# Two of VectorE's five solve steps moved ahead of other vector work

### What does this kernel compute?

```python
def mla_kv_rows(p_mla, pos, kv_norm_g, kn_rope_g):
    c = rmsnorm(p_mla[..., Q_LORA:Q_LORA + KV_LORA], kv_norm_g)
    kr = rope(rmsnorm(p_mla[..., Q_LORA + KV_LORA:MLA_COLS], kn_rope_g), pos)   # the rotary key
    return c, kr

# rwkv_inputs: the keys' modifications
    kk = heads((k * k_k).astype(jnp.float32))
    kk = kk / jnp.maximum(jnp.sqrt(jnp.sum(kk * kk, axis=-1, keepdims=True)), 1e-12)
    k_eff = k.astype(jnp.float32) * (1.0 + (a - 1.0) * k_a.astype(jnp.float32))

def wkv_scan(s0, r, w, k, v, kk, a):
    def step(S, inp):
        r_t, w_t, k_t, v_t, kk_t, a_t = inp
        sa = jnp.einsum('bhvk,bhk->bhv', S, -kk_t)
        S = (S * w_t[:, :, None, :] + sa[..., None] * (kk_t * a_t)[:, :, None, :]
             + v_t[..., None] * k_t[:, :, None, :])
        return S, jnp.einsum('bhvk,bhk->bhv', S, r_t)
```

### What does the change do?

In VectorE's loop `rope_key(f)` now stands behind `level_t(t, 1)` instead of ahead of it, and `key_mods(f)` behind `level_t(t, 4)`. What is computed, the loops of the other engines, and all waits and buffers stay the same.

```diff
@@ -1717,9 +1717,9 @@
             lats(f)
             level_d(t, 0)
             sample_scores(t, 1)
-            rope_key(f)
             level_t(t, 1)
             sample_scores(t, 2)
+            rope_key(f)
             mix_lora(f)
             level_d(t, 1)
             sample_scores(t, 3)
@@ -1736,9 +1736,9 @@
             qk_sums(f)
             level_d(t, 3)
             sample_scores(t, 7)
-            key_mods(f)
             level_t(t, 4)
             sample_scores(t, 8)
+            key_mods(f)
             keys(f)
             queries(f)
             sample_setup(t)
```

### What did one profiled run look like?

The page is one execution under the profiler, slowest core; times in us unless marked ns, Lnnn a source line. Parts: engine busy times, 40 slices in busy tenths (PEclk is TensorE's granted clock), DMA queues, the critical chain, the costliest instruction groups (busy, mean ns, idle before and its releaser), DMA issues. The chain is left out here.

```text
span 1928.9 us, 34297 instructions
## 1 busy us (share of the span) xinstructions
PE 1812.8 (94%) x14597; PEld 1353.1 (70%) x14597; DVE 1011.0 (52%) x1746; ACT 368.5 (19%) x918; POOL 690.5 (36%) x495
## 2 busy tenths in 40 slices
PE   4999999999998896999999899999999999899998
PEld 3566666666665664555556688888888888688887
DVE  1777777778767785455343543444334334414422
ACT  2332332333233221333400201110000110000000
POOL 2564464464454453444520022222221120543522
PEclk8999999999998897999999999999999999999999
DMA  8343143243232004210040211111111111233331
GB/s 333 115 149 101 56 154 101 64 146 102 70 129 56 24 13 110 95 45 1 1 188 12 90 44 44 44 44 44 44 44 44 44 44 53 90 124 108 126 98 64
DMA packets 70761, 157.12 MB, mean 81 GB/s; under 512 B 19273, under 2 KB 47769, under 8 KB 66514
## 3 DMA queue, kind: packets, MB, share of 16 engines
q1 hardware_dynamic: 66722, 114.23, 18.4%
q10 hardware_dynamic: 3888, 40.70, 5.9%
HBM read 126.80 MB, written 20.44 MB: 76 GB/s over the span
## 5 line engine op out<-in xcount | busy, mean ns | idle before, releaser
L2304 PE MATMUL psum<-mixT,wA 128*128 128x264 f32 x1408 | 337.3, 388 | 1.9 <-DVE rb L2546 1.5
L412 PE MATMUL psum<-wsl,xt 128*128 128x368 f32 (+1 forms) x1156 | 290.8, 458 | 12.9 <-DMA wsl<-in_w_in 9.7
L2304 PEld LDWEIGHTS psum<-mixT,wA 128*128 128x128 f32 x1408 | 268.4, 191 | 48.6 <-DVE rb L2546 1.7
L2304 PE MATMUL psum<-u_sum,wA 128*128 128x264 f32 x1232 | 297.4, 386 | 0.5 <-DVE u_sum L2529 0.5
L2304 PEld LDWEIGHTS psum<-u_sum,wA 128*128 128x128 f32 x1232 | 234.4, 190 | 41.0 <-issue 0.9
L412 PEld LDWEIGHTS psum<-wsl,xt 128*128 128x128 f32 (+1 forms) x1156 | 155.4, 173 | 96.4 <-issue 21.2
L2459 POOL TENSOR_TENSOR wA<-wA 128x512 f32<-128x512 f32 x22 | 29.0, 1316 | 427.2 <-DMA wA<-in_w_gate 229.1
L2304 PE MATMUL psum<-hid,wA 128*128 128x264 f32 x528 | 121.5, 386 | 2.1 <-DVE hid L2597 1.5
L2304 PEld LDWEIGHTS psum<-hid,wA 128*128 128x128 f32 x528 | 100.2, 190 | 19.9 <-issue 2.8
L2304 PE MATMUL psum<-mixT,u_sum 128*128 128x264 f32 x352 | 82.9, 393 | 9.4 <-POOL u_sum L2478 9.2
L2472 POOL TENSOR_TENSOR u_sum<-wA 128x1280 f32<-128x1280 f32 x8 | 25.1, 3140 | 184.0 <-DMA wA<-in_w_down 184.0
(11 more groups left out here) (363 smaller groups left out, 2933.1 us busy)
## 6 DMA issues: line engine op xcount, KB each, us to landing
wsl<-in_w_in ACTq DMA_DIRECT2D x27, 1472.0 KB, 6.9
wA<-in_w_down SPq DMA_DIRECT2D x32, 704.0 KB, 4.1
wA<-in_w_gate SPq DMA_DIRECT2D x22, 512.0 KB, 4.3
wA<-in_w_up SPq DMA_DIRECT2D x22, 512.0 KB, 4.4
mixed<-proj SPq DMA_DIRECT2D x8, 784.0 KB
xt<-in_x_tiles SPq DMA_DIRECT2D x9, 512.0 KB, 4.1
wsl<-in_w_in SPq DMA_DIRECT2D x3, 1472.0 KB, 13.2
out_y<-hid SPq DMA_DIRECT2D x1, 4224.0 KB, 12.0
```

Of the source, the lines that this page charges most:

```text
L412: return pe.matmul(out, lhsT, rhs, start=start, stop=stop)
L2304: ins = pe.matmul(pb[bank][:, 0:NW], left(k), right(k), start=first and k == 0, stop=k == depth - 1, skip_group_check=not first)
```

### How fast was the old version?

| what | value |
|---|---|
| time, median of 3 runs | 1930.74 us |
| profiled execution: time, span | 1930.67 us, 1928.9 us |
| granted TensorE clock, mean of the span | 0.977 |
| busy share of the span: TensorE matmul, VectorE, ScalarE, GpSimd | 94%, 52%, 19%, 36% |
| VectorE's `T1h` pass (L1574), 45 of them from 99.0 to 696.0 us | 691 ns each |
| TensorE waited for `T1h`, between 90 and 640 us | 18.0 us in 17 waits, the longest 2.0 us |
| TensorE waited for the end of the queries' rotation (L1516), same stretch | 3.6 us in 7 waits, the longest 0.8 us |

### Faster or slower?

The edit hardly moved the run time (+0.37%).

The kernel after takes 1937.24 us (median of 7 runs, 1931.06 to 1939.12) against 1930.44 us before on the same chip (7 runs, 1924.91 to 1933.16). The ratio is 1.0037, with a 95% interval of 1.0022 to 1.0051: slower by about 7 us.

The account below looks back on a forecast made before the run. The prediction took TensorE's idle time as the bound: a gain of 6.8 us and a loss of 7.8 us sum to +1.0 us. With some room for a missed rotation slot it expected 1932.5 us, range 1927 to 1940.

Parts of the forecast that it names:

- only idle time of TensorE counts: Where the change acts, TensorE is nearly always busy in a fixed order, so only its idle time was said to count.
- a forecast gain of 6.8 us: Second level: T1h ready before TensorE wants it, saving 0.80 us a tile, 6.8 us in eight tiles; rotary key little cost.
- a forecast loss of 7.8 us: Fifth level: queries' rotation ends later, costing 1.2 us in six tiles and 0.3 us in two, 7.8 us in all.
- The chain: Fifth level: VectorE waits about 1.4 us, keys' modifications and GpSimd's products move 2.1 us, rotation ends near 427.0 us.
- the net delay of a tile: Turning the queries: TensorE some 1.2 us later than before, with the gained 0.80 us already spent.
- the last but one tile: One of the last two tiles, without the two large GpSimd passes: a loss of 0.3 us each was reckoned.
- VectorE's steps sit out GpSimd's passes: Rotary key's 32-column steps last up to 1.29 us behind GpSimd's large passes; the queries' rotation steps slip through behind passes too.
- no change: Whole kernel: a time within 0.2% of before, given a chance of 0.50.
- The way named for a slower outcome: Rotation's first step misses its gap between GpSimd passes in six tiles, about 1.1 us each: about 1939 us; slower had 0.33.

### Why was the prediction right and wrong?

**The main cause.** The kernel is slower because, in the fifth level, VectorE goes to `T1h` 1.46 us before TensorE's product for it is ready. It stands still, the keys' modifications come late, GpSimd's products that wait for them come late, and the queries' rotation, whose steps sit out GpSimd's passes, ends late. TensorE waits 2.43 us for the queries instead of 0.47 us, in six tiles, and saves only 0.80 us in front. In the profiles the tiles in which TensorE's clock stays at its full level lose 1.1 us by this from the fourth level on, and those in which a stretch at the lower level follows the wait lose 2.7 us. With this move alone (the rotary key left where it was) the kernel took 1943.54 us against 1930.15 us before, 13.4 us slower. With the other move alone it took 1921.76 us, 8.4 us faster. With the idle time filled by the first two of the four steps of the keys' modifications, the kernel with both moves took 1924.41 us against 1937.24 us.

**What bounds the kernel.** The prediction said that only idle time of TensorE counts, since it runs in a fixed order and is nearly always busy. Right as far as it goes: where the clock was equal, the waits and the tile lengths moved together. But TensorE's busy time counts too when its clock falls.

**The second level: a forecast gain of 6.8 us.** The prediction said that moving `T1h` ahead of the rotary key removes a wait of 0.80 us per tile at almost no price. Alone the move measured 8.4 us by the medians, but its loop in the profile became only 3.9 us shorter. So the size held roughly, partly by luck, for two steps of the reasoning missed. It read the wait off one tile; over the tiles 1 to 7 before, it was 1.61, 1.55, 1.62, 0.80, 2.03, 0.79 and 1.22 us, and tile 0 had none. And it overlooked a price: VectorE idles 0.76 us for the product here too, and TensorE then waits 0.8 to 1.4 us for the low-rank inputs in four or five tiles, 4.4 us in sum; tile 0 pays this and saves nothing. The rest of the 8.4 us is not placed. The rotary key hardly got cheaper by moving either: two of its steps still took 1.27 and 1.01 us beside GpSimd's passes, and the whole took 3.4 us against 3.6.

**The fifth level: a forecast loss of 7.8 us.** The prediction said that VectorE waits for the product, that GpSimd's products and with them the rotation end late, and that TensorE loses 1.2 us a tile by it. The chain was told as it happened, and its terms came out close: VectorE's wait 1.4 us (measured 1.46), the net delay of a tile 1.2 us (1.1 in the tiles at full clock), 0.3 us in the last but one tile (0.29). The term that was missing is TensorE's clock. The longer wait is followed in some tiles by a stretch with a mean granted clock of 0.58 to 0.69, which adds 1.6 us: twice in the profiled execution of the changed kernel, three times in that of the kernel with this move alone. Without them tiles 0 to 6 of the changed kernel would be 3.4 us longer than before (6.6 less 2 x 1.6), where the forecast's terms give +1.9 for these seven tiles (7.5 less 5.6). The difference is the second level, which gained 3.4 us there instead of 5.6. Tile 7 is left out: it is 1.7 us shorter, but also ran at a higher mean clock (0.80 against 0.78).

The Trainium skill, page "TensorE: Matmul & The Clock Gate", section "Why this matters for your kernels", advises against idle gaps of TensorE between bursts of matmuls if the clock is not to drop to half. The runs agree in kind. They add that a wait of 2.43 us can already be followed by the lower clock, in two of six tiles of the changed kernel and in three of six with the fifth level's move alone. What decides in which tile it falls is not shown.

**GpSimd's passes.** The prediction took from the rows that VectorE's steps sit out GpSimd's passes. Right, and tried: with both moves, and GpSimd's two 1024-column passes put behind its two 512-column ones, the last two rotation steps took 1.01 and 1.31 us instead of 1.86 and 1.94 us, and the wait fell from 2.43 to 0.96 us. Steps that read one input from PSUM, the memory that TensorE writes, are not held: those of the queries' scaling took 0.42 and 0.29 us beside 512-column passes. The Trainium skill says the same: "Trainium Architecture — The Big Picture", section "What this means for kernel authors", calls the port pair that VectorE and GpSimd share an exclusive lock, and "GPSIMD Engine Reference", section "Specifications", names VectorE instructions with two SBUF inputs (SBUF is the on-chip working memory) as those that contend. Not every GpSimd operation held them here: beside a power over 24 columns that took 4.17 us from 412.03 us in the kernel before, two such VectorE steps, at 413.78 and 414.50 us, took their usual 0.69 us.

**The sum and the chances.** The forecast was +2 us with "no change" likeliest. The measured +6.8 us lies inside the range of 1927 to 1940 us, but on the side that was given 0.33, clear of 0.2%. The way named for a slower outcome, the rotation's first step missing its gap between two GpSimd passes, did not occur: that step ran in 0.42 us at 423.05, ahead of the pass that starts at 423.27. The step that failed is the fifth level's loss, sized at 7.8 us and measured at 13.4 us alone, for want of a price on a longer wait beyond its own length.

**What stays open.** How often the clock drops in the executions without a trace of the loop is not shown. Their mean granted clock is lower with the fifth level's move: 0.971 to 0.977 with a median of 0.973 in seven runs of the changed kernel, 0.971 to 0.974 in four runs with this move alone, against 0.972 to 0.979 with a median of 0.977 in 25 runs of the kernel before. An estimate from these means, (1 - mean clock) x time, puts the cost of the lower clock at up to 52 us in the changed kernel and 44 us before (each mean is known to 0.001, or 2 us). So the lower clock can account for as much as the whole loss of 7 us. This is an argument from means, not a proof.

Nor is all of this move's loss of 13.4 us placed. In the profile of the kernel with this move alone the loop grew by 7.1 us, and the work behind the loop, where nothing was changed, took 3.5 us more. TensorE's clock was lower there in places: 0.86 and 0.90 in two stretches of 50 us that had 0.93 before, though 0.97 against 0.93 in a third. Why it differs there is not shown. That execution, 1941.43 us, is the shortest of its four.

### What carries over to other kernels?

Before an operation is put ahead of others on an in-order engine, compare the time at which its input is ready with the time at which the engine would reach it: if the input comes later, everything behind inherits the difference. Put only as much work behind it as leaves the wait filled; here two of four steps turned a loss of 7 us into a gain of 6. Then measure each move alone: here the one move whose wait was mostly there to be saved gained 8.4 us by itself, more than both together in any form that was run. In these profiles a saved wait gave back its length at most, while a longer wait of TensorE sometimes cost 1.6 us more than its length, through the clock. And where VectorE and GpSimd alternate in SBUF, what a delayed step costs is set by the lengths of the passes next to it.

### What did the runs show of the hardware?

TensorE waits of one length, 2.43 us, at the same place of the same loop were followed by the lower clock in some tiles and not in others. The price was 1.6 us each time, two thirds of the wait itself. Waits of 0.47 us at that place (the kernel before, and with the second level's move alone) and of 0.95 us (with GpSimd's order changed) were followed by it in none of the six tiles of each kernel. With both moves made and the first two of the four key steps left ahead of `T1h`, the same happened once behind a wait of 1.76 us, in tile 0: the mean granted clock of the following 4 us was 0.68 (windows view of that kernel):

```profile
112.80:114.50 1.70, 0.01 (x1) 0.00 (x0) 1.44 (x5) 1.08 (x4) 0.00 (x0) 1.00 0.42 80
114.50:118.50 4.00, 3.93 (x40) 1.90 (x41) 3.83 (x6) 0.50 (x2) 1.78 (x2) 0.68 0.36 118
```

That tile took 73.66 us, 3.3 us more than before, in a kernel whose other tiles are all but one shorter than before. With the second level's move alone, where no such stretch followed, the same tile was 1.5 us longer than before, so some 1.8 us of the 3.3 go with the lower clock.
